# First FFN weight units in the ring and split before the pooled products, with the last pooled turn moved up

### Which function is being tuned?

```python
def _multiscale_pool(x, pool_w, pool_b, pool_scale):
    ...
    for g, w in enumerate(POOL_WINDOWS):               # windows 2, 4, 8, 16; 256 columns each
        ...
        outs.append((upper - lower) / count)           # mean of the last w rows
    pooled = (jnp.concatenate(outs, axis=-1) - x32).astype(x.dtype)
    y = jnp.einsum('bsgc,gcd->bsgd', pooled.reshape(B, S, N_POOL_GROUPS, POOL_GROUP), pool_w)
    return (y.reshape(B, S, D) + pool_b) * pool_scale

def _swiglu(x, w13, w2):
    h = x @ w13
    g, u = jnp.split(h, 2, axis=-1)
    return (jax.nn.silu(g) * u) @ w2

...
        x = _layer_norm(ALPHA * x + h, ln1_g[i], ln1_b[i])
        x = _layer_norm(ALPHA * x + _swiglu(x, ffn_w13[i], ffn_w2[i]), ln2_g[i], ln2_b[i])
```

### What was edited?

ScalarE and VectorE split the first two `up` units of the third layer in the normalisation that precedes pooling, and these units now use the ring. ScalarE's wait for the last pooled product (`pw_done`) and its splits after it are gone; so are VectorE's splits before the last block. On TensorE the last pooled turn comes after the first pooled product instead of the second, and the first turn for the FFN comes before the fourth pooled product instead of after it.

```diff
@@ def ahead_starts():
     at, _ = first_units()
-    return sorted(n for (i, stage), n in at.items() if stage in AHEAD_STAGES)
+    return sorted(n for (i, stage), n in at.items() if stage in AHEAD_STAGES and (stage, MIXER[i % 3]) != ("up", "pooling"))
@@ ScalarE, blocks
             if to_pooling(b):
                 act.wait_ge(a_lo_done, chunks_before(i, "down") + FC)
-            else:
-                if b % 2 and MIXER[i % 3] == "pooling":
-                    act.wait_ge(pw_done, 1)
+            elif half or MIXER[i % 3] != "pooling":
                 for k in range(AHEAD):
                     split_w(next_unit(i, half) + k)
             squares(0)
             for s in range(TB):
                 if s < TB - 1:
                     squares(s + 1)
-                if s == TB - 1 and not to_pooling(b):
+                if s == TB - 1 and to_pooling(b):
+                    for k in range(AHEAD):
+                        split_w(next_unit(i, half) + k)
+                elif s == TB - 1:
                     split_w(next_unit(i, half) + AHEAD)
                 transposed(b, s)
@@ VectorE, blocks
-            from_pooling = b % 2 and MIXER[i % 3] == "pooling"
+            from_pooling = half == 0 and MIXER[i % 3] == "pooling"
...
             for s in range(TB):
-                if s == TB - 1 and from_pooling:
-                    split_ahead()
                 normalise(i, half, s, last_unit, onward)
+            if to_pooling(b):
+                split_ahead()
@@ TensorE, pooling layer
                 pooled_out(0)
+                pool_turn(b - 1, TB - 1)
                 pooled_out(1)
-                pool_turn(b - 1, TB - 1)
                 pooled_out(2)
+                turn(b, 0)
                 pooled_out(3)
-                turn(b, 0)
                 turn(b, 1)
                 turns_end(b)
```

### What does the profiler show before the change?

How to read it: one execution, slowest core, us unless ns; L and a number is a source line. 1 busy time by engine, 2 the same in 40 slices (tenths; PEclk the granted TensorE clock), 3 DMA queues, 4 the chain that set the end, 5 groups by cost and what they waited for, 6 DMA issues and landing times.

```text
span 2355.7 us, 29361 instructions
## 1 busy us (share of the span) xinstructions
PE 2227.9 (95%) x10792; PEld 1837.6 (78%) x10792; DVE 1064.5 (45%) x1498; ACT 715.5 (30%) x1208; POOL 80.4 (3%) x98
## 2 busy tenths in 40 slices
PE   6998799999999889999999799999999979999998
PEld 5766588888888878888888688878886648888787
DVE  2576352223369976322334422233637745222334
ACT  2344332223232413222222322222324433222222
POOL 0000000000030002000000000000000000000000
PEclk9999799999999999999999899999999979999999
DMA  5211133332333005333332233323331103333231
GB/s 186 65 45 45 47 106 106 90 101 95 98 108 99 19 19 153 107 89 101 95 98 63 72 107 89 98 98 98 98 90 46 53 27 90 107 89 106 91 97 63
DMA packets 256390, 203.40 MB, mean 86 GB/s; under 512 B 6224, under 2 KB 235600, under 8 KB 256320
## 3 DMA queue, kind: packets, MB, share of 16 engines
q1 hardware_dynamic: 252688, 189.42, 26.7%
q0 software_dynamic: 3632, 13.02, 1.8%
HBM read 200.32 MB, written 2.10 MB: 86 GB/s over the span
## 4 chain that ended last, share of the span: by engine, by line
PE 75%; issue 22%; DVE 1%; ACT 1%; POOL 0%; DMA 0%; POOLq 0%; ACTq 0%; DVEq 0%
PE ps L1039 23%; PE ps L1040 23%; PE ps L1041 23%; PE ps L1343 3%; PE ps L1108 1%; DVE x_nat L766 1%; PE ps L1410 1%; ACT xT_hi L468 0%; PE ps L1119 0%; PE ps L1331 0%; PE ps L1364 0%; DMA raw<-in_w 0%; PE ps L1124 0%; DVE x_nat L750 0%; ACT prob L658 0%
## 5 line engine op out<-in xcount | busy, mean ns | idle before, releaser
L1039 PE MATMUL ps<-xT_hi,w_hi 128*128 128x512 f32 (+1 forms) x1752 | 678.3, 387 | 0.7
L1041 PE MATMUL ps<-xT_hi,w_lo 128*128 128x512 f32 (+1 forms) x1752 | 673.6, 385 | 0.0
L1040 PE MATMUL ps<-xT_lo,w_hi 128*128 128x512 f32 (+1 forms) x1752 | 673.3, 384 | 0.0
L705 DVE TENSOR_TENSOR w_lo<-raw,w_hi 128x1024 fp32r<-128x1024 f32 x338 | 414.3, 1249 | 362.3 <-ACT w_hi L455 361.8
L455 ACT ACTIVATE w_hi<-raw 128x1024 fp32r<-128x1024 f32 x338 | 355.8, 1058 | 696.6 <-PE ps L1041 693.0
L1041 PEld LDWEIGHTS ps<-xT_hi,w_lo 128*128 128x128 f32 x1752 | 329.2, 188 | 65.8
L1039 PEld LDWEIGHTS ps<-xT_hi,w_hi 128*128 128x128 f32 x1752 | 329.2, 188 | 65.2 <-issue 1.7
L1040 PEld LDWEIGHTS ps<-xT_lo,w_hi 128*128 128x128 f32 x1752 | 329.4, 188 | 63.1
L1024 DVE TENSOR_TENSOR hid<-gate,ps 128x512 f32 (+1 forms) x88 | 60.5, 687 | 673.9 <-PE ps L1041 673.9
L1039 PE MATMUL ps<-w_hi,a_hi 128*128 128x512 f32 x832 | 327.2, 393 | 10.8 <-ACT a_hi L458 10.8
L1041 PE MATMUL ps<-w_hi,a_lo 128*128 128x512 f32 x832 | 325.7, 391 | 0.0
(11 more groups left out here) (123 smaller groups left out, 1814.9 us busy)
## 6 DMA issues: line engine op xcount, KB each, us to landing
raw<-in_w SPq DMA_DIRECT2D x264, 512.0 KB, 4.0
raw<-in_wqkv SPq DMA_DIRECT2D x48, 512.0 KB, 3.8
raw<-in_pw SPq DMA_DIRECT2D x24, 512.0 KB, 4.0
raw<-in_wo SPq DMA_DIRECT2D x16, 512.0 KB, 3.5
ln_gb<-in_g POOLq DMA_DIRECT2D x8, 512.0 KB, 4.2
ln_gb<-in_b POOLq DMA_DIRECT2D x8, 512.0 KB, 5.8
x_nat<-in_x SPq DMA_DIRECT2D x4, 512.0 KB, 6.1
out<-x_nat SPq DMA_DIRECT2D x4, 512.0 KB, 2.6
```

The costliest lines, as they stand in the source:

```text
L705: nc.vector.tensor_tensor(weight_lo(u), raw[:, r, :], weight_hi(u).bitcast(f32), ALU.subtract).then_inc(w_lo_done, 1)
L1039: nc.tensor.matmul(dst, lhs[0], rhs[0], start=start, stop=False, skip_group_check=check)
L1040: nc.tensor.matmul(dst, lhs[0], rhs[1], start=False, stop=False, skip_group_check=check)
L1041: return nc.tensor.matmul(dst, lhs[1], rhs[0], start=False, stop=stop, skip_group_check=check)
```

### How fast was the old version?

| what | value |
|---|---|
| median of 3 runs | 2359.86 us (2354.95 to 2360.16) |
| the profiled execution | 2357.53 us |
| its span | 2355.7 us |
| mean granted TensorE clock | 0.976 |
| PE busy | 2227.9 us, 95% of the span |
| DVE busy | 1064.5 us, 45% |
| ACT busy | 715.5 us, 30% |
| PE busy, 1272.0 to 1286.8 us | 14.80 of 14.80 us, clock 1.00 |
| PE busy, 1286.8 to 1312.0 us | 19.61 of 25.20 us, clock 0.93 |
| PE busy, 1312.0 to 1345.0 us | 23.10 of 33.00 us, clock 0.74 |
| PE busy, 1345.0 to 1400.0 us | 55.00 of 55.00 us, clock 1.00 |

### Faster or slower?

New time over old: 0.995, so faster.

| what | before | after |
|---|---|---|
| median, five runs of each on one chip | 2356.34 us (2354.95 to 2360.16) | 2345.94 us (2344.43 to 2346.97) |
| ratio, with its 95% interval | | 0.995 (0.9936 to 0.9964) |
| span of the profiled execution | 2355.7 us | 2344.1 us |
| PE busy | 2227.9 us | 2226.5 us |
| mean granted clock | 0.976 | 0.979 |

The kernel became half a per cent faster: 10.4 us by the medians, 11.6 us by the profiled spans; by the interval of the ratio the gain lies between 8.5 and 15.1 us. TensorE's work is the same; what went away is time in which it stood still.

A forecast was written before the change was run, and what follows sets the result against it. TensorE waits for the vector and scalar engines between the second FFN, pooling and the third; 11.3 - 1.1 + 2.5 = 12.7 us, plus half the clock's 2.4, makes 14 us: 2346 us, range 2340 to 2352.

The forecast's parts named there:

- clock term: At the third layer's first FFN products: if the clock holds across the shorter gap, 24 matmuls save about 2.4 us; half counted.
- the 14 us: Whole gain forecast: first FFN product 12.7 us earlier, plus half of the clock's 2.4 us.
- The main cause: In the pooling normalisation, ScalarE held the squares for the last pooled product and two weight splits; VectorE idled 11.76 us.
- The chain up to the first FFN product: From pooling to the third FFN: its first product starts 11.3 - 1.1 + 2.5 = 12.7 us earlier.
- the first normalised block: After pooling's last turn: first block normalised at 1298.5 instead of 1309.8, 11.3 us earlier.
- The turn behind the third product: On TensorE: the first block's turn stands behind the third pooled product (about 1301), giving back some 1.1 us.
- The low halves off the path: On VectorE: the units' low halves, 2.35 us between two blocks, leave the path and release about 2.5 us.
- The gain lasts to the end: Behind the first FFN product TensorE is busy without gaps, so the whole gain lasts to the end.
- The one way of ending slower that was named: Ring units make up products wait for slots, about 5 us at each first pair beyond the gain: 2368 us; slower 0.03.

### Why was the prediction right, and where its clock term failed?

The forecast was 2346 us, 14 us less than the 2359.86 us known then; the measured median is 2345.94 us, with 2356.34 us for the kernel before beside it. The time was met more closely than the change: the 14 us were 10.4 by the medians and 12.92 in the passage itself, 1.1 too many, and two more runs of the kernel before brought its median 3.5 us below the one the forecast started from. A start 3.5 us too high and a gain 3.6 us too large cancelled, so the hit to a tenth of a microsecond is luck. The interval of the measured ratio, 8.5 to 15.1 us, does hold the 14 us.

**The main cause, as forecast: the first normalisation's squares were held on ScalarE behind a wait for the last pooled product and two weight splits.** With only these squares let go, the passage from the second FFN through pooling to the third (from the residual addition of the second FFN's last block to the third FFN's first gate activation) fell from 56.98 to 48.68 us, 8.30 of the 12.92 us of the whole change. About 1 us of the 8.30 is the clock, which came back earlier in that run; the start of the third FFN's first product, which is free of that, came 6.96 of 12.79 us earlier. With everything else of the change kept but the squares held again (and the first FFN turn, which needs them, back behind the fourth pooled product), it took 51.84 us, so 7.8 of the 12.92 us were lost. The wait is the order of one engine's program: ScalarE had nothing to do for 5.98 us before those splits, yet the squares could not pass them. The Trainium skill says in "TensorE: Matmul & The Clock Gate", under "Architectural detail", that the queues of ScalarE and VectorE are strictly first in, first out. The traces here agree: the squares stayed 9.43 us behind the wait that was put back.

**The other two parts, each smaller, help each other.** They are TensorE's new order (the last pooled turn and the first FFN turn one product earlier) and the ring (both weight units split early into ring slots). Starting from the squares let go alone (48.68 us), the new order gave 1.85 us (46.83) and the ring then 2.77 us (44.06). The other way about, the ring gave 1.20 us (47.48) and the order then 3.42 us, which is one pooled product. With the squares let go, it is TensorE's own order that holds the first FFN turn: in the order of before the turn starts 20.8 us into the passage, behind the fourth product, and in the new order 17.3 us, behind the third, each time 2.4 us after its block is normalised. The difference of 1.57 us between the two ways lies for 0.98 us in the clock: with the squares let go alone the first FFN unit's 24 products took 4.28 us, because the clock came back during them, and 5.26 us with the order or the ring added, so an earlier start was partly a longer slow stretch.

**The chain up to the first FFN product was met term by term.** Forecast was the first normalised block 11.3 us earlier; set against the passage's start it came 11.4 us earlier. The turn behind the third product was to give back 1.1 us and gave back 1.0, measured at that block's copy out of PSUM. The low halves off the path were to bring 2.5 us and brought 2.4. In sum 12.7 us were forecast and 12.79 measured (39.51 to 26.72 us after the start of the passage).

**The step that failed is the clock.** The prediction said that if the clock held across the shorter gap, 24 products would save another 2.4 us, and counted half of that. It did not hold. The pause ahead of these products shrank from 5.22 to 3.72 us, but the granted clock was 0.50 over the first 24 products in both kernels, which is 1.2 of 2.4 GHz, and they took 5.26 us in both. From the first FFN product to the first gate it was 17.47 us before and 17.34 after, so 0.13 us came in place of the 1.2 that were booked. Before, the clock had fallen in an earlier pause (5.44 us ahead of the first FFN turn, whose eight transposes then ran at 0.50); the change did away with that pause and the next, and the one left was enough: the mean granted clock was 0.85 over it and 0.50 behind it. The term was right in size and wrong in its condition: with 26 products whose results are not used put into the pause, the granted clock was 1.00, the 24 products took 2.94 us, and the passage fell by another 2.53 us. So about 2.5 us stay on the table behind the change, by one profiled execution of each kernel.

**The gain lasts to the end, as forecast.** From the first gate activation to the end there were 1015.2 us before and 1015.0 us after. The one way of ending slower that was named, up products waiting for ring slots at a price of about 5 us for each of the first pairs, did not come: a wait for slots would have lengthened this stretch or the 17.34 us ahead of it. No row stood behind that price.

**Why the whole moved less than the passage.** In the profiled executions the passage of the changed kernel began 1.5 us later (1285.03 against 1283.52 us), although the change touches nothing ahead of it. Over seven kernels that begin alike this start lay between 1282.83 and 1286.71 us. That later start, inside a spread of 3.9 us and not a cost of the change, is what separates 12.9 us in the passage from 11.6 us between the profiled spans. What makes the stretch ahead of the passage vary stays open.

### What carries over to other kernels?

When an idle engine holds a small instruction that others wait for, look at what stands ahead of it in that engine's program: moving a wait behind the work that does not need it can bring more than moving the work itself (7 to 8.3 us here, against 1.2 to 3.4 us for either other part). Then ask what holds the chain next: here it was TensorE's own order. Measure a local change between two fixed events in the trace, as runs of one kernel spread over 2 to 7 us; but compare the clock inside that interval too, since it moved the passage by as much as 1 us between kernels. When a stall gets shorter, do not book a higher clock behind it from one row: pauses of the same length ended at either clock here.

### What did the runs show of the hardware?

- Pauses of nearly the same length ended differently. With the squares held again, TensorE stood still 3.55 us and its next eight transposes took 1.09 us, at the full clock; with TensorE's order of before put back, it stood still 3.56 us and its next eight took 1.78 us at 0.57, and with only the squares let go, 3.57 us and 1.97 us at 0.50. In the changed kernel a pause of 3.7 us was followed by half clock. What decides between them stays open.
- The way back was not fixed either. After the pause the first FFN unit's 24 products took 5.26 us in four kernels, 4.75 us with the squares held again and 4.28 us with only the squares let go, with mean granted clocks of 0.50, 0.57 and 0.65. The Trainium skill ("TensorE: Matmul & The Clock Gate", "The HAM clock gate") says that the gate has two states, 1.2 and 2.4 GHz, set by how busy the engine has been of late. The rows agree with two levels: the spacing of these products was 0.213 us in the slow stretches and 0.119 us in the fast ones, and a mean between is a mix of both.
- Products whose results nobody uses can pay: 26 of them, 3.36 us of work in a pause, made the passage 2.53 us shorter.
